# PEER expert rows: u and v joined in one table, one indirect gather of 2 MB for each tile into two ring slots

**Profiler page.** How to read it: one execution, slowest core, us unless ns; L and a number is a source line. 1 busy time by engine, 2 the same in 40 slices (tenths; PEclk the granted TensorE clock), 3 DMA queues, 4 the chain that set the end, 5 groups by cost and what they waited for, 6 DMA issues and landing times.

```text
span 437.5 us, 4104 instructions; the slowest of 8 cores (435.2 to 437.5 us)
## 1 busy us (share of the span) xinstructions
PE 265.5 (61%) x1728; PEld 117.6 (27%) x1728; DVE 137.0 (31%) x262; ACT 51.2 (12%) x134; POOL 62.3 (14%) x70
## 2 busy tenths in 40 slices
PE   2999999999888899855943300000002657564864
PEld 1344444444344544221411200000000212221431
DVE  4433000000632400120440499999774000000002
ACT  1532000000402300000100022222112000000000
POOL 1000000000000000000046114444333232320000
PEclk9999999999969758985685555555555555556798
DMA  8999999999999999999999999999999999999991
GB/s 235 324 346 349 332 340 343 334 333 342 343 333 332 338 347 336 333 345 336 339 313 344 344 344 338 340 342 345 318 342 346 339 339 345 336 345 328 333 324 57
DMA packets 20547, 143.53 MB, mean 328 GB/s; under 512 B 2300, under 2 KB 2684, under 8 KB 4512
## 3 DMA queue, kind: packets, MB, share of 16 engines
q1 hardware_dynamic: 10832, 75.77, 51.5%
q0 software_dynamic: 9360, 67.11, 45.0%
q10 hardware_dynamic: 336, 0.37, 0.4%
HBM read 142.99 MB, written 0.26 MB: 327 GB/s over the span
## 4 chain that ended last, share of the span: by engine, by line
PE 38%; DMA 37%; DVE 16%; another core or an unknown queue 5%; issue 2%; ACT 1%; POOLq 0%; POOL 0%; DVEq 0%; ACTq 0%
DMA ring<-in_peer_v,rows 19%; DMA ring<-in_peer_v,last_rows 10%; DVE ring L1098 9%; PE psum L397 7%; PE psum L389 7%; DMA ring<-in_w_pq 7%; PE psum L356 4%; PE psum L379 3%; PE psum L556 3%; PE psum L570 2%; PE psum L440 2%; PE psum L414 2%; DMA square<-in_rows 2%; PE psum L399 1%
## 5 line engine op out<-in xcount | busy, mean ns | idle before, releaser
L671 PE MATMUL psum<-ring,hT 128*32 128x256 f32 x496 | 53.0, 568 | 121.4 <-DMA ring<-in_peer_v,rows 121.4
L1098 DVE SCALAR_TENSOR_TENSOR ring<-ring,psum 128x2048 f32<-128x2048 f32 x32 | 71.4, 2283 | 6.5 <-DMA ring<-in_peer_u,rows 6.5
L327 POOL DMA_INDIRECT ring<-in_peer_u,rows x32 | 30.1, 941 | 260.1 <-DVE rows L1080 218.3
L671 PEld LDWEIGHTS psum<-ring,hT 128*32 128x32 f32 x496 | 19.7, 145 | 154.1 <-ACT hT L808 89.1
L327 POOL DMA_INDIRECT ring<-in_peer_v,rows x31 | 29.0, 936 | 61.2 <-PE psum L671 34.9
L623 PE MATMUL psum<-ring,qpT 128*32 128x256 f32 x256 | 24.7, 535 | 21.2 <-DMA ring<-in_w_pq 17.4
L397 PE MATMUL psum<-ring,hT 128*128 128x512 f32 x64 | 34.9, 626 | 0.0
L389 PE MATMUL psum<-ring,hT 128*64 128x512 f32 x128 | 30.6, 622 | 0.0
L1104 DVE BATCH_NORM_STATS2 own_stats<-psum 128x6 f32<-128x256 f32 x1 | 0.4, 432 | 96.0 <-PE psum L684 96.0
L947 DVE COPY qp<-psum 128x512 f32<-128x512 f32 x1 | 0.7, 692 | 70.6 <-PE psum L414 70.6
L356 PE MATMUL psum<-square,ckv 36*128 36x512 f32 (+1 forms) x18 | 15.3, 1044 | 8.2 <-DMA square<-in_rows 8.2
(11 more groups left out here) (199 smaller groups left out, 260.5 us busy)
## 6 DMA issues: line engine op xcount, KB each, us to landing
ring<-in_w_ch SPq DMA_DIRECT2D x16, 1024.0 KB, 20.4
ring<-in_w_wo SPq DMA_DIRECT2D x16, 1024.0 KB, 26.2
ring<-in_w_pq SPq DMA_DIRECT2D x16, 1024.0 KB, 29.8
ring<-in_w_b SPq DMA_DIRECT2D x8, 1024.0 KB, 18.3
ring<-in_w_kvq SPq DMA_DIRECT2D x8, 960.0 KB, 18.8
ring<-in_w_uq SPq DMA_DIRECT2D x3, 768.0 KB, 16.6
ring<-in_x_all SPq DMA_DIRECT2D x2, 1024.0 KB, 8.6
ring<-in_w_uk SPq DMA_DIRECT2D x2, 1024.0 KB, 12.3
```

The lines of the kernel that those rows point to most:

```text
L327: pool.indirect_dma_start(ring[:, n % RING, :], None, table[:, :], bass.IndirectOffsetOnAxis(ap=rows[:, g:g + 1], axis=0)).then_inc(gather ...
L671: last = mm(ps[h][rows_of(j), 0:HALF_W], mixing[:, g, :], v_part(g)[:, j, h], start=False, stop=False)
L1098: nc.vector.scalar_tensor_tensor(out=slot("u", g), in0=slot("u", g), scalar=1.0, in1=h1_rows, op0=ALU.mult, op1=ALU.mult, accum_out=dot[:, ...
```

**Old kernel.**

| what | before |
|---|---|
| median of 3 runs (lowest, highest) | 438.38 us (438.21, 438.85) |
| the profiled execution's own time | 439.35 us |
| span of its slowest core, core 3 | 437.5 us |
| spans of the 8 cores | 435.2 to 437.5 us |
| TensorE busy | 265.5 us (61%) |
| VectorE busy | 137.0 us (31%) |
| GpSimd busy | 62.3 us (14%) |
| moved by DMA | 143.53 MB in 20547 packets, mean 328 GB/s |

**Reference program.**

```python
def peer_ffn(x, w_query, sub_keys, expert_u, expert_v):
    def block(xb):
        q = (xb @ w_query).reshape(PEER_BLOCK, PEER_HEADS, 2, D_HALF)
        s = jnp.einsum('thcd,ckd->thck', q, sub_keys)
        top_s, top_i = lax.top_k(s, PEER_TOPK)
        cand = top_s[:, :, 0, :, None] + top_s[:, :, 1, None, :]
        best_s, best_c = lax.top_k(cand.reshape(...), PEER_TOPK)
        ...
        idx = i1 * N_KEYS + i2                       # 32 tokens x 8 heads x 16 rows on each core
        g = jax.nn.softmax(best_s, axis=-1)
        u = expert_u[idx]                            # rows of 2048 float32, 8 KB
        a = jax.nn.gelu(jnp.einsum('thkd,td->thk', u, xb))
        return jnp.einsum('thk,thkd->td', g * a, expert_v[idx])

h = layer_norm(DEEPNORM_ALPHA * h + peer_ffn(h, ...), ln2_g, ln2_b)
```

**Patch.**

`peer_u` and the (column-reordered) `peer_v` are joined on the host to one table `peer_uv` whose row is 16 KB, u then v. The ring keeps its 15 slots; for the gathers 14 of them form 7 pairs, and tile g goes into pair g % 7 with one indirect DMA of 128 rows x 16 KB for tiles 0 to 29. A pair is free when the v tile 7 places earlier has been used (for the first seven: when the latest weight load in either of the two slots has been used). Tiles 30 and 31 are gathered apart at the end, from views of the same table, in the order u30, u31, v30, first half of v31, second half of v31, each with its own semaphore; the row numbers of the views are computed on VectorE beside the others. The fill matmuls after tiles 23 to 29 go; ten stand behind tile 29.

```diff
--- before.py
+++ after.py
@@ -61,9 +61,10 @@
 KEY_TILES = [(0, P), (P, P), (2 * P, META)]
 KV_W = KV_RANK + D_ROPE + Q_RANK
 RING = 15
+PAIRS = RING // 2
 BN = 6
 HALF_W = W // 2
-WARM_FROM, WARM_TO = 23, 30
+WARM_MATMULS = 10
 
 
 class Columns:
@@ -131,11 +132,11 @@
           + [("uq", k) for k in range(QT)] + [("b", k) for k in range(KT // 2)] + [("uk", k) for k in range(2)]
           + [("uv", k) for k in range(2)] + [("wo", k) for k in range(KT)] + [("pq", k) for k in range(KT)])
 N_LOADS = len(STREAM)
-STREAM += [("u", g) for g in range(TILES)] + [("v", g) for g in range(TILES)]
+LATE = (TILES - 2, TILES - 1)
 PLACE = {item: n for n, item in enumerate(STREAM)}
 
 
-def build(nc, x_all, early_in, rows_in, middle_in, weights, peer_u, peer_v, out):
+def build(nc, x_all, early_in, rows_in, middle_in, weights, peer_uv, out):
     ctx = ExitStack()
 
     def sb(name, shape, dt=F32):
@@ -179,7 +180,7 @@
         best, bi = sb("best", [P, TOPK]), sb("bi", [P, TOPK], U32)
         bhl, bhlf = sb("bhl", [P, 2, TOPK], U32), sb("bhlf", [P, 2, TOPK])
         key = sb("key", [P, 2, TOPK])
-        row_f, rows, last_rows = sb("row_f", [P, TOPK]), sb("rows", [P, TILES], U32), sb("last_rows", [P, 2], U32)
+        row_f, rows, late_rows = sb("row_f", [P, TOPK]), sb("rows", [P, TILES], U32), sb("late_rows", [P, 5], U32)
         gate, gsum = sb("gate", [P, TOPK]), sb("gsum", [P, 4])
         dot, acted = sb("dot", [P, TILES]), sb("acted", [P, TILES])
 
@@ -217,7 +218,9 @@
 
 
         landed = [sem(f"landed{s}") for s in range(RING)]
-        gathered = [sem(f"gathered{s}") for s in range(RING)]
+        gathered = [sem(f"gathered{s}") for s in range(PAIRS)]
+        late_u_landed = [sem(f"late_u{g}_landed") for g in LATE]
+        next_to_last_v_landed, last_v_landed = sem("next_to_last_v_landed"), [sem(f"last_v{h}_landed") for h in range(2)]
         early_loaded, rows_loaded, middle_loaded = sem("early_loaded"), sem("rows_loaded"), sem("middle_loaded")
         blocks_made, rows_spread, rows_copied = sem("blocks_made"), sem("rows_spread"), sem("rows_copied")
 
@@ -254,19 +257,24 @@
         best_shifted, gate_exped, rows_ready, gated = (sem("best_shifted"), sem("gate_exped"), sem("rows_ready"),
                                                        sem("gated"))
         gelu_done, mixing_ready = sem("gelu_done"), sem("mixing_ready")
-        first_half_landed, first_half_done = sem("first_half_landed"), sem("first_half_done")
+        first_half_done = sem("first_half_done")
         out_ready, stored = sem("out_ready"), sem("stored")
 
+        def pair(g):
+            lo = 2 * (g % PAIRS)
+            return ring[:, lo:lo + 2, :].rearrange("p s n -> p (s n)")
+
         def slot(kind, k, width=D):
+            if kind in ("u", "v"):
+                return pair(k)[:, 0:D] if kind == "u" else pair(k)[:, D:2 * D]
             return ring[:, PLACE[kind, k] % RING, 0:width]
 
         def wait_landed(eng, kind, k):
             n = PLACE[kind, k]
-            if n < N_LOADS:
-                eng.wait_ge(landed[n % RING], 16 * (n // RING + 1))
-            else:
-                loads = len(range(n % RING, N_LOADS, RING))
-                eng.wait_ge(gathered[n % RING], 16 * (n // RING + 1 - loads))
+            eng.wait_ge(landed[n % RING], 16 * (n // RING + 1))
+
+        def wait_gathered(eng, g):
+            eng.wait_ge(gathered[g % PAIRS], 16 * (g // PAIRS + 1))
 
         def wait_slot_free(eng, n):
 
@@ -277,6 +285,15 @@
                     eng.wait_ge(hT_odd, KT // 2)
                 else:
                     eng.wait_ge(used[kind], k + 1)
+
+        def wait_pair_free(eng, g):
+
+            if g >= PAIRS:
+                eng.wait_ge(used["v"], g - PAIRS + 1)
+            else:
+                latest = max(n for n in range(N_LOADS) if n % RING in (2 * g, 2 * g + 1))
+                kind, k = STREAM[latest]
+                eng.wait_ge(used[kind], k + 1)
 
 
         spread_banks = (0, 1, 2, 4, 5, 6, 7, 0, 1)
@@ -317,22 +334,24 @@
                                   ident[0:ROW_PARTS, 0:ROW_PARTS].unsqueeze(2).to_broadcast([ROW_PARTS, ROW_PARTS, T])
                                   ).then_inc(blocks_made, 1)
 
-            half_rows = peer_v.rearrange("e (h n) -> (e h) n", h=2)
-            for kind, g in STREAM[N_LOADS:]:
-                if kind == "u" and g % TOPK == 0:
+            def gather(o, table, index, done):
+                pool.indirect_dma_start(o, None, table, bass.IndirectOffsetOnAxis(ap=index, axis=0)).then_inc(done, 16)
+
+            for g in range(LATE[0]):
+                if g % TOPK == 0:
                     pool.wait_ge(rows_ready, g // TOPK + 1)
-                n, table = PLACE[kind, g], peer_u if kind == "u" else peer_v
-                wait_slot_free(pool, n)
-                if (kind, g) != ("v", TILES - 1):
-                    pool.indirect_dma_start(ring[:, n % RING, :], None, table[:, :],
-                                            bass.IndirectOffsetOnAxis(ap=rows[:, g:g + 1], axis=0)
-                                            ).then_inc(gathered[n % RING], 16)
-                else:
-
-                    for h in range(2):
-                        pool.indirect_dma_start(ring[:, n % RING, h * D // 2:(h + 1) * D // 2], None, half_rows,
-                                                bass.IndirectOffsetOnAxis(ap=last_rows[:, h:h + 1], axis=0)
-                                                ).then_inc(gathered[n % RING] if h else first_half_landed, 16)
+                wait_pair_free(pool, g)
+                gather(pair(g), peer_uv[:, :], rows[:, g:g + 1], gathered[g % PAIRS])
+
+            half_rows = peer_uv.rearrange("e (h n) -> (e h) n", h=2)
+            quarter_rows = peer_uv.rearrange("e (h n) -> (e h) n", h=4)
+            for i, g in enumerate(LATE):
+                wait_pair_free(pool, g)
+                gather(slot("u", g), half_rows, late_rows[:, i:i + 1], late_u_landed[i])
+            gather(slot("v", LATE[0]), half_rows, late_rows[:, 2:3], next_to_last_v_landed)
+            for h in range(2):
+                gather(slot("v", LATE[1])[:, h * D // 2:(h + 1) * D // 2], quarter_rows, late_rows[:, 3 + h:4 + h],
+                       last_v_landed[h])
 
         @block.tensor
         def _(pe):
@@ -665,25 +684,28 @@
 
             for g in range(TILES - 1):
                 pe.wait_ge(mixing_ready, g + 1)
-                wait_landed(pe, "v", g)
+                if g in LATE:
+                    pe.wait_ge(next_to_last_v_landed, 16)
+                else:
+                    wait_gathered(pe, g)
                 for h in range(2):
                     for j in range(J):
                         last = mm(ps[h][rows_of(j), 0:HALF_W], mixing[:, g, :], v_part(g)[:, j, h],
                                   start=False, stop=False)
                 last.then_inc(used["v"], 1)
-                if WARM_FROM <= g < WARM_TO:
-
-                    for n in range(2):
-                        mm(ps[2][:, 0:HALF_W], ident, h1_alpha[:, n * HALF_W:(n + 1) * HALF_W], start=True, stop=True)
+                if g == LATE[0] - 1:
+
+                    for n in range(WARM_MATMULS):
+                        mm(ps[2][:, 0:HALF_W], ident, h1_alpha[:, 0:HALF_W], start=True, stop=True)
 
 
             g = TILES - 1
             pe.wait_ge(mixing_ready, g + 1)
-            pe.wait_ge(first_half_landed, 16)
+            pe.wait_ge(last_v_landed[0], 16)
             for j in range(J):
                 last = mm(ps[0][rows_of(j), 0:HALF_W], mixing[:, g, :], v_part(g)[:, j, 0], start=False, stop=True)
             last.then_inc(first_half_done, 1)
-            wait_landed(pe, "v", g)
+            pe.wait_ge(last_v_landed[1], 16)
             for j in range(J):
                 last = mm(ps[1][rows_of(j), 0:HALF_W], mixing[:, g, :], v_part(g)[:, j, 1], start=False, stop=True)
             last.then_inc(used["v"], 1)
@@ -1073,9 +1095,12 @@
                 link(nc.vector.scalar_tensor_tensor(out=row_f[:, :], in0=key[:, 0, :], scalar=float(N_KEYS),
                                                     in1=key[:, 1, :], op0=ALU.mult, op1=ALU.add))
                 if batch == BATCHES - 1:
+                    step(nc.vector.tensor_scalar(late_rows[:, 0:2], row_f[:, TOPK - 2:TOPK], 2.0, None, ALU.mult))
+                    step(nc.vector.tensor_scalar(late_rows[:, 2:3], row_f[:, TOPK - 2:TOPK - 1], 2.0, 1.0,
+                                                 ALU.mult, ALU.add))
                     for h in range(2):
-                        step(nc.vector.tensor_scalar(last_rows[:, h:h + 1], row_f[:, TOPK - 1:TOPK], 2.0, float(h),
-                                                     ALU.mult, ALU.add))
+                        step(nc.vector.tensor_scalar(late_rows[:, 3 + h:4 + h], row_f[:, TOPK - 1:TOPK],
+                                                     4.0, float(2 + h), ALU.mult, ALU.add))
                     settle()
```

(9 more changed lines are left out.)

**Effect.** Faster: a run takes 0.53% less time than it did.

The changed kernel takes 436.1 us (median, 435.7 to 437.3) beside 438.6 us: a ratio of 0.9947, 95% interval 0.9926 to 0.9968, or 2.3 us less by that ratio (1.4 to 3.2).

The account below looks back on a forecast made before the run. The prediction took the transfers to bound the kernel where the change acts, and summed 438.4 - 1.8 (small packets) - 1.2 (joined rows) + 0.3 (clock at the tail) = 435.7 us, range 429 to 440.5.

Parts of the forecast that it names:

- The path: From 245 to 420 us the DMA engines are busy 0.99 to 1.00 at 331 to 343 GB/s; TensorE waits for gathers.
- three terms: Forecast sum: 438.4 - 1.8 (small packets) - 1.2 (joined rows) + 0.3 (tail clock) = 435.7 us.
- The transfers bound the kernel while it gathers: Gather stretch: VectorE's 2.28 us and TensorE's 1.93 us a tile fit beside the 3.1 us in which 1 MB arrives.
- What goes away is small packets: Gathers' queue: thirty gathers fewer drop 480 packets, 30 per engine, at 40 to 80 ns each, saving 1.2 to 2.4 us.
- Joined rows: Gathers' queue: 3840 row starts saved, 240 per engine; if each were worth 5 ns, 1.2 us more.
- The place of a row in memory hardly matters: Weights read in order and gathered rows read at random come at the same rate, about 340 GB/s.
- The queue does not run dry: Seven pairs, 14 MB, are 41 us of transfers; a pair is held about 6 us after landing; covers 224 to 260 us too.
- The tail stays as it is: End: 6 us from last landing; ten fills at 0.42 us should raise the clock, otherwise 0.5 to 0.8 us are added.
- The feared other side: Gathers: 16 KB rows spread less evenly over memory and engines, 340 GB/s falls by 1%, and the time is 440.3 us.

**Why the prediction was right.**

The prediction gave 435.7 us, 2.7 us less than before; measured were 436.1 us and 2.3 us less (ratio 0.9947, 0.9926 to 0.9968). The main cause of the gain is the length of a gathered row. With rows of 16 KB the cores drew 344.1 GB/s between 245 and 410 us, with rows of 8 KB 337.9. With everything else of the change kept and only the rows cut back to 8 KB, in two gathers of 1 MB for each tile, the rate was 338.1 GB/s and the ratio to before 1.001 (0.9995 to 1.0024). That it is the rows and not the size of a gather, which changed with them, rests on the packets' times, 755 ns for a row of 16 KB against 2 x 384 ns, and on no run that separates the two.

The path was forecast rightly, and the direction follows from it. That the number came so near is in part luck: of its three terms one was six times too large, one about half of what was measured or less, and the third stood for another cost than the one that came.

- **The transfers bound the kernel while it gathers.** Right. The DMA share was 0.99 from 245 to 410 us in both kernels, and the work of VectorE and TensorE on a tile, 2.3 and 1.9 us, fits in the 6.1 us in which a 2 MB gather arrives.
- **What goes away is small packets: 480 completion packets at 40 to 80 ns, worth 1.8 us.** Wrong in size. A completion packet takes 9.0 ns, so they are worth 480 x 9 / 16 = 0.3 us. The estimate took the mean of a queue whose packets carry about 1 KB each for one of 4 bytes. With 30 short gathers added, so that there were 65 gathers and 1040 completions again, the rate stayed at 343.4 GB/s. The Trainium skill, DMA: Bandwidth & Descriptors, "Anatomy of one DMA", counts some 2 us of fixed cost for each DMA. With seven pairs queued no such cost was seen here: the 30 added gathers left the DMA share at 0.99 and the ratio at 0.9968 (0.9956 to 0.9981).
- **Joined rows, 5 ns for each one saved, worth 1.2 us.** The right term, set too low. A saved row is worth 2 x 383.7 - 755.0 = 12.4 ns, over 3840 rows and 16 engines 3.0 us; three more traces with rows of 16 KB give 755.4 to 758.7 ns, so 2.1 us is the low end. With rows of 4 KB a piece took 196.1 ns, so a cut costs 2 x 196.1 - 383.7 = 8.5 ns there too. The two terms came to 3.0 us in the forecast and to 3.3 us in the traces of the two kernels: one error made up for the other.
- **The place of a row in memory hardly matters.** Right for the order and the layout: joined table and interleaved order with rows of 8 KB gave the old rate.
- **The queue does not run dry.** Right: from 224 to 285 us every core's DMA share stayed at 0.96 or more, and GpSimd refilled a pair of ring slots about 5 us after its landing. (Seven pairs are 14.7 MB and at 341 GB/s 43 us of transfers, not 41.) The queue has a margin, and the run with rows of 4 KB went over it: there one core's first u tile started at 275.5 us instead of 252 to 260, and the DMA share was 0.00 from 275 to 280 us.
- **The tail stays as it is, with 0.3 us put in for a clock that may stay low.** Partly wrong. The forecast took 0.42 us for a fill; that is one of a fill's two records, and ten fills took 5.6 to 6.5 us. They ran past the landing of the v tile before the last and stood in the chain of waits on 7 of 8 cores: from the last landing to the end it took 7.2 us on average instead of 6.6, and with five fills 6.6 again. They did raise the clock, as forecast: the granted clock stood at 0.50 (1.2 GHz) when they began and at 1.00 (2.4 GHz) when they were done, and the last half tile took 0.61 us. Without any fill it took 0.9 to 1.1 us, and the ratio to before was 0.9935 (0.9909 to 0.9961), not to be told from 0.9947. So the tail cost 0.5 us where 0.3 us had been put in, but for fills of 5.6 to 6.5 us instead of 4.2, and not for a low clock.

In the traces the last row landed 3.7 us earlier on the mean of the cores (425.8 us, before 429.6), of which 0.6 us is an earlier start of the gathers; the tail gave back 0.5, and the mean span fell by 3.2 us (436.2 to 433.0). The slowest core, which sets the time, gained less: 437.5 to 435.5 us. On it one of the 16 DMA engines landed its last row at 428.0 us, when the other cores had all theirs by 426.4.

The feared other side, 16 KB rows that spread less evenly and cost 1% of the rate, did not occur: the rate rose by 1.8%.

**What to carry to other kernels.**

Where, as here, the gathers' queue is full and the DMA share at 0.99, the bytes and the row length set the time; 30 more short gathers, and 20 us more work for GpSimd in the same stretch, left the rate at 343.4 GB/s beside 344.1. So data that are always fetched by the same index belong side by side in one row. Here a row had 8 to 12 ns beside its bytes, 4% of a row of 4 KB (8.5 of 196 ns) and 3% of one of 8 KB (12.4 of 384 ns): worth taking, and small. Read a term's size from the packets of its own kind, not from a queue's mean, and before multiplying a matmul's time, count how many records one matmul has.

**What the runs showed of the hardware.**

- A float32 matmul has two records: ten fill matmuls (128x128 by 128x256) stand as x20, a v tile's eight as x16. A fill's records follow each other at 0.43 us at a granted clock of 0.50 and at 0.22 us at 1.00 (core 7 of the changed kernel, before and after the clock rose at 425.5 us).
- Gathers into 64 of the 128 partitions, the lower and the upper half in turn, run at 209 GB/s; with all 128 partitions in one gather it is 344 GB/s. The Trainium skill, SBUF — State Buffer, "Door 1: The DMA port swizzle", gives 196 GB/s for partitions 0 to 63 at 1 MiB, on 8 of 16 ports. The Trainium skill, SBUF — State Buffer, "Can I just issue two DMAs to hit both halves?", says that two transfers on the two halves do not add up. The trace agrees, with 212 GB/s in 50 us of gathers at a DMA share of 1.00.
- With all 8 cores streaming into 128 partitions, a completion packet of 4 bytes takes 9 ns, a row of 64 bytes (into 16 partitions) 11 ns, one of 4 KB 196 ns, of 8 KB 384 ns and of 16 KB 755 to 759 ns. Whether the few ns of a row are the engine's or the memory's is not settled.
- With rows of 4 KB, one core's trace has 21.7 us between the start of TensorE's last matmul on the query weights and the move of the semaphore that it raises; before the change it is 3.0 to 8.3 us on cores 0 to 3 and 0.7 us on the others. The cause is open.
